# Seven-product blocks in the two feed-forward output stages: six a half, with raw slots of their own

## What was changed

FO_K goes from four to six blocks a half, so that 16 units of each chunk are left. The gaps between blocks within a half are two to four units (they were five to seven), and nine units of the second chunk and one of the first stand behind the last block. A block's weights and their sums get three slots of their own (two tiles of 512 columns each) beside the fifth slot; units alone use the four raw slots. The next block's two loads are issued once the second quarter of the block now running is converted. The sums are made by four operations on 512 columns, at the three list entries ahead of the block (t1 and t3 behind entry -3, t2 behind -2, t4 behind -1). The activation sums are made in three rounds (entries 4, 12, 27) and not two (6, 15). x is brought back from memory later (in the first layer all of it behind the last block, in the second its last two pieces), as is the last gain. Core of the diff:

```diff
--- before.py
+++ after.py
@@ -43,9 +43,10 @@
 SILU_AT, KEEP_AT, UP_AT, MUL_AT = 3, 10, 3, 7
 FF_UNITS = FF_FIRST + FF_NEXT * (PAIRS - 1)
 FKT = FH // P
-FO_K = 4
-FO_GAPS = ((10, 0), (5, 0), (1, 4), (1, 6), (1, 8)), ((6, 0), (6, 0), (4, 3), (1, 6), (1, 9))
-FO_SUMS_AT = (6, 15)
+FO_K = 6
+FO_GAPS = (((8, 0), (3, 0), (2, 0), (2, 1), (0, 3), (0, 3), (1, 9)),
+           ((7, 0), (3, 0), (3, 0), (2, 2), (0, 3), (0, 2), (1, 9)))
+FO_SUMS_AT = (4, 12, 27)
 
...
-        fo_hi = at("fo_hi", [P, FO_K, 4, P], o_ah, F32R)
-        fo_lo = at("fo_lo", [P, FO_K, 4, P], o_ah + 8192, F32R)
+        fo_hi = [at(f"fo_hi{r}", [P, 2, 3, P], o_ah + (0, 3072, 12288)[r], F32R) for r in range(FO_K // 2)]
+        fo_lo01 = [at(f"fo_lo{r}", [P, 2, 3, P], o_ah + 6144 + 3072 * r, F32R) for r in range(2)]
+        fo_lo = {"fo1": fo_lo01 + [at("fo_lo2", [P, 2, 3, P], o_x + 12288, F32R)],
+                 "fo2": fo_lo01 + [at("fo_lo3", [P, T, D], o_x, F32R)[:, :, 3 * NB:3 * NB + 3 * P].rearrange("p t (k n) -> p t k n", k=3)]}
+        in_g = at("in_g", [P, 6, NB], o_ga)
+        fo_slots = {"fo1": [in_x[:, k] for k in range(3)],
+                    "fo2": [at("in_gb", [P, 2, NB], o_gb + 4096)[:, :, :], in_g[:, 0:2, :], in_g[:, 2:4, :]]}
...
-        FO_STEPS = 2 * (FO_K + 6)
-        FO_STEP = {"t2": 1, "u2": FO_K + 1, "u3": FO_K + 2, "gate": FO_K + 3, "up": FO_K + 4, "rest": FO_K + 5}
+        FO_STEPS = 2 * (3 * FO_K + 6)
+        FO_STEP = {"t1": 1, "t2": 2, "t4": 3} | {key: 3 * FO_K + n + 1 for n, key in enumerate(("u2", "u3", "gate", "up", "rest"))}
         T2_STEPS = [1 + 2 * b + (at > MUL_AT) for b, at in enumerate(SUM_AFTER)]
         STEPS = {"t2": T2_STEPS, "t4": [n + 1 for n in T2_STEPS], "rows": 1 + 2 * sum(at <= MUL_AT for at in SUM_AFTER),
...
+        def act_seven(act, name, c, b, n, q):
+            u0 = gemms[name]["u0"]
             if q == 0:
-                act.wait_ge(ahead_in, landed)
+                act.wait_ge(ahead_in, fo_ahead_no(name, FO_K * c + b))
+            elif q == 1:
+                act.wait_ge(up_in, fo_up_no(name, FO_K * c + b))
             else:
-                act.wait_ge(raw_full[slot], (cyc + j // SLOTS) * 16 + 16)
-            act.wait_ge(unit_used, (cyc + j // SLOTS) * SLOTS + slot + 1)
-            nc.scalar.activation(wh[:, slot, half:], raw[:, slot if q else SLOTS, half:], ACT.Copy).then_inc(hi_done, 1)
...
-        def dve_seven(dve, cyc, j, q):
-            slot, half = j % SLOTS, NB if q == 1 else 0
-            dve.wait_ge(hi_done, (cyc + j // SLOTS) * SLOTS + slot + 1)
-            nc.vector.tensor_tensor(wl[:, slot, half:], raw[:, slot if q else SLOTS, half:], wh[:, slot, half:].bitcast(F32),
-                                    ALU.subtract).then_inc(lo_done, 1)
-
-        def dve_weight_sums(dve, cyc, j, landed, t2_made):
...
+                act.wait_ge(ff_step, fo_t_no(name, c, b, "t1" if q == 2 else "t4"))
+            act.wait_ge(unit_used, u0 + n + 1)
+            nc.scalar.activation(quarter_of(wh, n, q), fo_source(name, q), ACT.Copy).then_inc(hi_done, 1)
+
+        def dve_seven(dve, name, n, q):
+            dve.wait_ge(hi_done, gemms[name]["u0"] + n + 1)
+            nc.vector.tensor_tensor(quarter_of(wl, n, q), fo_source(name, q), quarter_of(wh, n, q).bitcast(F32), ALU.subtract)\
+              .then_inc(lo_done, 1)
+
+        def act_out_unit(act, name, n):
+            s, r = gemms[name], OUT_UNIT_AT.index(n)
+            act.wait_ge(raw_full[r % SLOTS], fo_raw_no(s, r))
+            act.wait_ge(unit_used, s["u0"] + n + 1)
+            nc.scalar.activation(wh[:, n % SLOTS, :], raw[:, r % SLOTS, :], ACT.Copy).then_inc(hi_done, 1)
+
+        def dve_out_unit(dve, name, n):
+            s, r = gemms[name], OUT_UNIT_AT.index(n)
+            dve.wait_ge(hi_done, s["u0"] + n + 1)
+            nc.vector.tensor_tensor(wl[:, n % SLOTS, :], raw[:, r % SLOTS, :], wh[:, n % SLOTS, :].bitcast(F32), ALU.subtract)\
+              .then_inc(lo_done, 1)
+
+        def dve_weight_sum(dve, name, c, b, key):
+            up, t31, t24 = fo_slots[name]
+            k = FO_K * c + b
+            behind = OUT_AT[k - 1] + (3 if key == "t1" else 4) if k else 0
+            dve.wait_ge(lo_done, SLOTS + gemms[name]["u0"] + behind)
+            if key == "t1":
+                dve.wait_ge(ahead_in, fo_ahead_no(name, FO_K * c + b))
+                dve.wait_ge(up_in, fo_up_no(name, FO_K * c + b))
+                nc.vector.tensor_tensor(t31[:, 0, :], up[:, 0, :], up[:, 1, :], ALU.add)
+                nc.vector.tensor_tensor(t31[:, 1, :], up[:, 0, :], fifth[:, 0, :], ALU.add).then_inc(ff_step, 1)
+            elif key == "t2":
+                dve.wait_ge(ff_step, fo_t_no(name, c, b, "t1"))
+                nc.vector.tensor_tensor(t24[:, 0, :], t31[:, 1, :], up[:, 1, :], ALU.add).then_inc(ff_step, 1)
+            else:
+                dve.wait_ge(ff_step, fo_t_no(name, c, b, "t2"))
+                nc.vector.tensor_tensor(t24[:, 1, :], t24[:, 0, :], fifth[:, 1, :], ALU.add).then_inc(ff_step, 1)
 
...
         def pool_bring_x(pool, name, out_name):
             pool.wait_ge(x_moved, x_moved_no(name, 1))
+            u0 = SLOTS + gemms[out_name]["u0"]
+            last = OUT_AT[2 * FO_K - 1]
             for n in range(8):
-                pool.wait_ge(lo_done, SLOTS + gemms[out_name]["u0"] + 4 + 2 * n)
+                if n == (0 if out_name == "fo1" else 6):
+                    pool.wait_ge(unit_used, u0 + last + 4)
+                    at_n = last + 4 - n
+                elif n == 0:
+                    at_n = 4
+                pool.wait_ge(lo_done, u0 + at_n + n)
                 pool.dma_start(x[:, :, n * HB:(n + 1) * HB], dram_x[:, :, n * HB:(n + 1) * HB]).then_inc(x_moved, 16)
 
...
+            def block(k):
+                c, b = OUT[OUT_AT[k]][1:3]
+                sp.dma_start(fifth, columns(2 * c, b)).then_inc(ahead_in, 16)
+                sp.dma_start(fo_slots[name][0], columns(2 * c + 1, b)).then_inc(up_in, 16)
+
+            for r, n in enumerate(OUT_UNIT_AT):
+                _, c, u, _ = OUT[n]
+                if r < SLOTS:
                     sp_unit(sp, cyc, n, columns(c, u))
-                if kind == "seven" and q == 1:
-                    sp_unit(sp, cyc, n, columns(2 * c + 1, u))
-                    sp_behind(sp, cyc, n + 3, columns(*OUT[n + 3][1:3]))
-                if n + 1 in OUT_AT:
-                    sp.dma_start(raw[:, SLOTS, :].rearrange("p (k n) -> p k n", k=2), columns(2 * OUT[n + 1][1], OUT[n + 1][2]))\
-                      .then_inc(ahead_in, 16)
+                else:
+                    sp.wait_ge(lo_done, SLOTS + s["u0"] + OUT_UNIT_AT[r - SLOTS] + 1)
+                    if r < 2 * SLOTS:
+                        sp.sem_inc(raw_full[r % SLOTS], 4 * (len(OUT) - len(OUT_UNIT_AT)))
+                    sp.dma_start(raw[:, r % SLOTS, :].rearrange("p (k n) -> p k n", k=2), columns(c, u)).then_inc(raw_full[r % SLOTS], 16)
+                if r == SLOTS - 1:
+                    sp.wait_ge(ff_step, ff_stepped({"fo1": "ff1", "fo2": "ff2"}[name], PAIRS, 1))
+                    block(0)
+                for k in range(2 * FO_K - 1):
+                    if n == OUT_AT[k] + 5:
+                        sp.wait_ge(lo_done, SLOTS + s["u0"] + OUT_AT[k] + 2)
+                        block(k + 1)
...
-                    pe_seven(pe, cyc, n, ht_hi, ht_lo, 2 * b, lambda k: (fo_hi[:, b, k, :], fo_lo[:, b, k, :]),
+                    pe_seven(pe, cyc, n, ht_hi, ht_lo, 2 * b, fo_block_sums(name, b),
...
-                        act_seven(act, cyc, n, q, fo_ahead_no(name, FO_K * c + u))
+                    if kind == "seven":
+                        act_seven(act, name, c, u, n, q)
                     else:
-                        act_unit(act, cyc, n)
+                        act_out_unit(act, name, n)
                 if n == 5:
                     act_ff_turn(act, turned_from, PAIRS - 1)
                 if n - 2 in FO_SUMS_AT:
-                    b = FO_SUMS_AT.index(n - 2) + 1
-                    act_sums_hi(act, fo_sums[:, :, :, :], fo_hi[:, 2 * (b - 1):2 * b, :, :], summed_no(name, b) + 1)
+                    r = FO_SUMS_AT.index(n - 2)
+                    act.wait_ge(ff_summed, summed_no(name, r + 1) + 1)
+                    nc.scalar.activation(first_sums(ht_hi, 4 * r), fo_sums[:, :, 0, :], ACT.Copy)
+                    act_sums_hi(act, fo_sums[:, :, 1:4, :], fo_hi[r][:, :, :, :], summed_no(name, r + 1) + 1)
                 if n - SLOTS in OUT_AT and OUT[n - SLOTS][2] == FO_K - 1:
...
-                if kind == "seven" and q == 0:
-                    dve_weight_sums(dve, cyc, n, fo_ahead_no(name, FO_K * c + u), fo_stepped(name, c, FO_STEP["t2"] + u))
                 if n >= AHEAD:
-                    if kind == "seven" and q < 2:
-                        dve_seven(dve, cyc, n, q)
+                    if kind == "seven":
+                        dve_seven(dve, name, n, q)
                     else:
-                        dve_unit(dve, cyc, n)
```

(62 more changed lines are left out.)

## What the kernel has to compute

```python
D_MODEL = 2048; SEQ = 256; D_FF = 5632        # float32 throughout
def swiglu(h, w_in, w_out):
    z = h @ w_in
    a, b = z[..., :D_FF], z[..., D_FF:]
    return (jax.nn.silu(a) * b) @ w_out       # (256 x 5632) @ (5632 x 2048)
...
    h = h + swiglu(rmsnorm(h, ffn_norm_g[i]), ffn_w_in[i], ffn_w_out[i])
```

## Baseline

| what | us |
|---|---|
| median of 3 runs | 2389.59 (2388.85 to 2390.91) |
| the profiled execution's own time | 2391.39 |
| its span, first to last instruction | 2389.4 |
| TensorE busy | 2369.1 (99%) |
| VectorE busy | 1848.3 (77%) |
| ScalarE busy | 1398.8 (59%) |
| mean DMA rate | 203 GB/s |

### Profiler output for the unedited kernel

How to read it: one execution, slowest core, us unless ns; L and a number is a source line. 1 busy time by engine, 2 the same in 40 slices (tenths; PEclk the granted TensorE clock), 3 DMA queues, 4 the chain that set the end, 5 groups by cost and what they waited for, 6 DMA issues and landing times.

```text
span 2389.4 us, 34793 instructions
## 1 busy us (share of the span) xinstructions
PE 2369.1 (99%) x12027; PEld 1977.8 (83%) x12027; DVE 1848.3 (77%) x2570; ACT 1398.8 (59%) x1939; POOL 195.2 (8%) x252
## 2 busy tenths in 40 slices
PE   9999999999999999999999999999999999999998
PEld 7888888887888888888887888998888888888887
DVE  5568878677899999987667535767799999997766
ACT  5665458656666666655445445655666666664444
POOL 1000000000111111200000000000121111111000
PEclk9999999999999999999999999999999999999999
DMA  7775554555889787866566775344788887867655
GB/s 233 244 217 177 165 152 165 167 186 176 273 205 248 207 230 227 222 199 208 196 212 196 219 231 168 126 140 133 241 229 243 212 246 207 234 176 242 217 179 176
DMA packets 249217, 485.23 MB, mean 203 GB/s; under 512 B 19770, under 2 KB 22074, under 8 KB 248592
## 3 DMA queue, kind: packets, MB, share of 16 engines
q1 hardware_dynamic: 216768, 410.51, 52.5%
q0 software_dynamic: 31760, 72.16, 14.9%
q10 hardware_dynamic: 576, 1.05, 0.1%
HBM read 474.21 MB, written 9.44 MB: 202 GB/s over the span
## 4 chain that ended last, share of the span: by engine, by line
PE 94%; DVE 3%; DMA 2%; ACT 1%; issue 1%; SPq 0%; ACTq 0%; DVEq 0%
PE g L1466 10%; PE g L1467 10%; PE g L1468 10%; PE g L362 6%; PE g L364 6%; PE g L363 6%; PE g L1973 4%; PE g L1975 4%; PE g L1974 4%; PE m L1294 3%; PE m L1295 3%; PE m L1293 3%; PE g L1294 2%; PE g L1295 2%; PE g L1293 2%; DMA raw<-in_w_ffn_out 1%
## 5 line engine op out<-in xcount | busy, mean ns | idle before, releaser
L350 DVE TENSOR_TENSOR wl<-raw,wh 128x1024 fp32r<-128x1024 f32 (+1 forms) x500 | 601.0, 1216 | 328.5 <-ACT wh L346 321.7
L346 ACT ACTIVATE wh<-raw 128x1024 fp32r<-128x1024 f32 (+1 forms) x499 | 519.1, 1052 | 468.1 <-PE g L364 128.8
L1466 PE MATMUL g<-wh,act_hi 128*128 128x512 f32 x640 | 250.5, 391 | 0.0
L1468 PE MATMUL g<-wh,act_lo 128*128 128x512 f32 x640 | 249.3, 390 | 0.0
L1467 PE MATMUL g<-wl,act_hi 128*128 128x512 f32 x640 | 249.3, 389 | 0.0
L1232 ACT ACTIVATE wh<-in_x 128x1024 fp32r<-128x1024 f32 (+1 forms) x160 | 152.7, 955 | 106.6 <-PE g L1468 69.5
L1466 PE MATMUL g<-wh,ht_hi 128*128 128x512 f32 x544 | 212.1, 390 | 0.3 <-DVE wl L350 0.3
L1467 PE MATMUL g<-wl,ht_hi 128*128 128x512 f32 x544 | 211.8, 389 | 0.0
L1468 PE MATMUL g<-wh,ht_lo 128*128 128x512 f32 x544 | 211.8, 389 | 0.0
L1394 DVE TENSOR_TENSOR wl<-raw,wh 128x1024 fp32r<-128x1024 f32 x160 | 195.5, 1222 | 13.1 <-ACT wh L1389 3.4
L362 PE MATMUL g<-wh,act_hi 128*128 128x512 f32 x512 | 203.3, 397 | 0.9 <-DVE wl L350 0.4
(11 more groups left out here) (546 smaller groups left out, 5116.8 us busy)
## 6 DMA issues: line engine op xcount, KB each, us to landing
raw<-in_w_in SPq DMA_DIRECT2D x111, 512.0 KB, 4.5
raw<-in_w_ffn_in SPq DMA_DIRECT2D x106, 512.0 KB, 4.8
raw<-in_ffn_w_in SPq DMA_DIRECT2D x106, 512.0 KB, 4.8
raw<-in_w_ffn_out SPq DMA_DIRECT2D x88, 512.0 KB, 5.3
raw<-in_ffn_w_out SPq DMA_DIRECT2D x88, 512.0 KB, 5.2
raw<-in_nsa_w_in SPq DMA_DIRECT2D x80, 512.0 KB, 4.3
raw<-in_w_out SPq DMA_DIRECT2D x32, 512.0 KB, 4.3
raw<-in_nsa_w_out SPq DMA_DIRECT2D x32, 512.0 KB, 4.9
```

The lines of the kernel that those rows point to most:

```text
L346: nc.scalar.activation(wh[:, j % SLOTS, 0:n], raw[:, j % SLOTS, 0:n], ACT.Copy).then_inc(hi_done, 1)
L350: nc.vector.tensor_tensor(wl[:, j % SLOTS, 0:n], raw[:, j % SLOTS, 0:n], wh[:, j % SLOTS, 0:n].bitcast(F32), ALU.subtract).then_inc(lo_don ...
L1466: nc.tensor.matmul(dst, h, whk, start=(t in starts and k == 0), stop=False)
L1468: ins = nc.tensor.matmul(dst, l, whk, start=False, stop=(last and k == 1))
```

## A guess before measuring

TensorE was taken to bound the output stages, its products following without a gap. From 2389.6 us, 5.4 us of spared products came off and 13 us of waits were added: 2397 us, range 2383 to 2407.

## Timing with the edit

The edit cost 1.2% of the run time.

| what | before | after |
|---|---|---|
| median, us | 2389.74 | 2417.53 (2416.86 to 2418.86) |
| ratio of the medians | | 1.0117, 95% interval 1.0099 to 1.0134 |
| the profiled execution's own time, us | 2391.39 | 2416.86 |
| its span, us | 2389.4 | 2415.0 |
| TensorE busy, us | 2369.1 | 2372.9 |

The kernel became slower by 28 us (1.17%). The 24 products are gone from the count, yet TensorE is busy longer, at a lower mean clock.

What follows compares the result with a forecast made beforehand.

Steps and rivals of the forecast that it cites:

- The spared work: Output stages, both layers: 24 TensorE products fewer at 0.227 us each, 5.4 us less on the path that sets the end.
- Waits at the close blocks: First half: TensorE waits 1, 3.5, 0.7 and 0.7 us at blocks two to five; about 6.5 us a layer, 13 in all.
- Load time and VectorE's work: At a block: second load 4.6 us from issue to first sum; VectorE 4.1 us for quarters, 2.8 for sums.
- The strongest way to the other side: Block loads land in under 4 us, VectorE keeps four entries' lead, waits some 1 us: 2385 us; faster by over 0.2%: 0.27.
- The later loads of x and of the last gain: Behind the last block: some 27 us of units follow, so these loads should cost nothing.

## Afterwards

### Why the prediction was right in its direction and wrong in its size

The measured outcome is 28 us slower, from 2389.7 to 2417.5 us; the forecast was 2397. More than half of the loss has one cause, which the forecast did not have: **the order of the load list at the start of each output stage.** The change put the first block's two loads, and the wait for the last feed-forward gate that frees their slot, ahead of the load of the fifth unit. In the first layer no load left for 9.8 us, and the fifth unit's left 5.3 us later than in the kernel before, behind a megabyte, and landed after another 9.55 us; TensorE stood still for 5.15 us in the first layer and 3.0 in the second, and the granted clock then fell towards 1.2 GHz (0.50 from 1052 to 1056 us in the first layer, a mean of 0.70 from 2176 to 2180 us in the second). With only these loads and their wait moved behind three unit loads (the start mended, below) the kernel took 2402.5 us, 15 less. The 11.4 us that then remain over the kernel before lie at the close blocks: without the later blocks' loads 10.7 of them go. With the wait left and only the two loads moved it took 2410.0, so the wait and the megabyte count for some 7.5 us each, uncertain by several us.

Point by point:

- **The spared work, 24 products at 0.227 us or 5.4 us: right.** The trace after has 24 matmul records less. The 0.227 was read from rows of the input stage; the output stages' products follow each other at the same distance, before and after. With the block loads and most of VectorE's weight sums taken away and the start mended, so that next to no waits were left, the kernel was 4.4 us faster than before (ratio 0.9981, 0.9972 to 0.9991, or 2 to 7 us), which fits.
- **Waits at the close blocks, 13 us in all: the mechanism was right and the waits of about that size.** With the start mended, TensorE's waits were 6.9 us in the first layer and 5.6 in the second, 12.5 together. In the first layer they lay otherwise than forecast: 2.8 us at the second block (forecast 1), of which 1.5 stay without any block loads, behind a round of activation sums; 2.9 at the third (forecast 3.5), behind a VectorE that stood 2.8 us for the block's loads; 0.6 at the fourth and none at the fifth (forecast 0.7 each). The time they cost was larger: that kernel was 11.4 us slower than before, or 16.8 with the 5.4 spared ones counted. The sum took the waits alone, without what a wait does to the clock: in the profiled execution the granted clock was near 0.5 over some four microseconds after the 2.9 us wait and after one of 2.2 (products 0.43 us apart). Its three fellows had a higher mean clock (0.998 or 0.999, against 0.996) and were 2.5 to 2.8 us faster, so the clock's share differs from execution to execution, and no run sets it apart.
- **Load time and VectorE's work, named apart in the forecast, are one loop.** A block's loads go out when VectorE has converted the second quarter of the block before; they took 5.2 to 5.7 us from the second issue to the first sum in most blocks of the changed kernel, 6.2 in one and 7.5 in another, where the forecast had 4.6; VectorE then makes the sums and conversions up to the next second quarter, and the loop closes. In the changed kernel it took 12.25 us where TensorE needs 10.2 from block to block (two units between), and shortening either leg helps: with the later blocks' loads left out the time fell by 10.7 us, with their sums cut to an eighth by 11.5, with both by 16.1. With the short sums the loop took 10.3 us. An expectation of 3 to 6 us for the shorter sums missed this, as it counted only what stands behind the wait and not that the next load also leaves earlier. Only moving the sums one list entry later, with no work or load taken away, gained 7.0 us.
- **The strongest way to the other side, loads under 4 us and waits near 1 us: did not happen.** In the changed kernel no block load that VectorE waited for took under 4.9 us, and even with the start mended the waits came to 12.5 us.
- **The later loads of x and of the last gain cost nothing: borne out where the trace shows it.** At the border behind the first output stage TensorE waits 1.3 us in both kernels, and for the same reason (VectorE's x).

The step that failed is the list of what can make TensorE wait. The forecast asked of every block but the first where its loads come from and when they leave. The start of the stage stood in its sum at nothing, without a reason, though the diff shows the first block's wait and loads ahead of the loads of the next units in one engine's list, and in the trace before the fifth unit's load leaves at 1036.3 us, while that wait ends at 1040.6 in the changed kernel. It measured 15 us. A second term at nothing was the clock after a wait: some 29 products at half clock, about 6 us in the changed kernel, part of them within those 15.

### What to carry to other kernels

A list of loads is issued in order, so a wait that is put into it holds up every load behind it, also those that are free to go. When a prefetch with its own condition is added, ask which loads stand behind it and when their consumers run dry, and put it behind as many of them as it can bear; here three places were worth 15 us. Price a wait of the matrix engine with the clock that it may lose, and look for loops in which a load is released by the engine that waits for the load: there, either leg shortens the time, and the order of work inside that engine costs nothing to change (one list entry was worth 7.0 us here).

### What the runs showed of the hardware

In the changed kernel the granted clock fell to 0.50 shortly before or behind the end of single waits of 5.15, 3.03 and 3.74 us, and products of 512 columns then followed each other every 0.43 us in place of 0.227. After two others, of 2.86 and 3.04 us, it stayed at full. With the start mended it fell after waits of 2.90 and 2.19 us and stayed at full after one of 2.77. So the length of a wait alone did not decide it here. The Trainium skill, TensorE: Matmul & The Clock Gate, Part 1, tells of a clock that is halved when TensorE was idle and comes back with sustained work; the trace agrees in both levels (0.50 and 1.00 granted).

Loads ran at 389 GB/s over 8 us, with all DMA engines busy, when six loads of 512 KB were issued within 4.3 us. At that rate a load landed 9.55 us after its issue, where the median of the program's loads from this weight into the raw slots is 4.9 us. The Trainium skill, DMA: Bandwidth & Descriptors, section Where 436 GB/s comes from, puts the ceiling on the SBUF side at 435 GB/s and the HBM side's limit for a core at about 358, and says that the latter binds for transfers between the two. The 389 GB/s measured here, with one core running, are above it, so the measurement decides: that limit did not bind.
